# A hybrid decoder step on eight cores: early row loads behind another cast, the fold of w_a in three parts, squares and scalings at other places

### What does this kernel compute?

```python
h = rmsnorm(x) * g_mix                       # x: (2048, 1024) per core
u, q, f, v, og, ga, gb = split(h @ w_in)     # w_in: (1024, 4608)
pooled = trailing_means(u) - u               # 4 channel groups, windows 2/4/8/16
ya = ((pooled @ w_pool) * pool_scale) @ w_a  # w_pool: 4 blocks of 128x128; w_a: (512, 1024)
yb = (rmsnorm(hgrn2(q, f, v)) * silu(og)) @ w_b
x  = x + (sigmoid(ga) * ya + sigmoid(gb) * yb) @ w_out
x  = x + relu(rmsnorm(x) @ w_up)**2 @ w_down
```

### Which lines change?

Three edits. The early row loads are held back by the cast of ga0 instead of that of w_a, and no longer count as readers of w_a. The four folds of w_a, so far issued together, are issued in three parts, one unit apart, and the first half of each is written back by ScalarE, the second by VectorE. In groups 0 to 2 the squares (`pre`), the scalings (2.4 units later), the transposing DMAs and the loads that reuse their slots stand at other units; the first one or two tiles earlier, the third later; the scaling by `g_mix` of group 1 begins 1.5 units later.

```diff
 def fold_wa2(gg): ...
                 P.add("pe", ... h.matmul(ps[:, b, :], lhsT=wpb[...], rhs=wa[:, gg, half * 512:(half + 1) * 512], ...),
                       reads=r_wpb.bufs + [raw], writes=[b_ps[b]])
-                P.add("dve", ... h.tensor_copy(out=wa[:, gg, half * 512:(half + 1) * 512], in_=ps[:, b, :]), reads=[b_ps[b]], writes=[raw])
+                if half:
+                    P.add("dve", ... h.tensor_copy(out=wa[:, gg, half * 512:(half + 1) * 512], in_=ps[:, b, :]), reads=[b_ps[b]], writes=[raw])
+                else:
+                    act(wa[:, gg, 0:512], ps[:, b, :], AF.Copy, [b_ps[b]], [raw])
 def group(g): ...
-                    A(21.1 + 0.3 * t, lambda t=t: (..., early.update({t: xload(x_rows(1, t), 128, r_wa.bufs)})))
-                A(24.1, lambda: [fold_wa2(gg) for gg in range(4)])
+                    A(21.1 + 0.3 * t, lambda t=t: (..., early.update({t: xload(x_rows(1, t), 128, r_w[SLOT["ga0"]].bufs)})))
+                for t, gs in ((24.1, (0,)), (25.1, (1, 2)), (26.1, (3,))):
+                    A(t, lambda gs=gs: [fold_wa2(gg) for gg in gs])
 ...
-                for t, z in enumerate((0, 1, 2, 13 if g == 0 else 9.5)):
+                for t, z in enumerate((0, 1, 2, 10.5 if g == 0 else 8)):
                     if g > 0 or t == 3:
                         tl.later(z, lambda t=t: xl.update({t: xload(x_rows(g + 1, t), 128)}))
-                for t, z in enumerate((10, 13, 16, 19) if g == 0 else (7, 11, 14, 17)):
+                for t, z in enumerate((8, 11, 17, 19.5) if g == 0 else (5.5, 9, 12, 17)):
                     tl.later(z, lambda t=t: pre(t))
                     tl.later(z + 2.4, lambda t=t: rfin[t][0]())
                     tl.later(z + 3.6, lambda t=t: (..., rfin[t][1]()))
                 for k in range(8):
-                    tl.later(24.2 + 0.6 * k, lambda k=k: scale_rows(N, bN[0:4], gmix, k, 512))
-            for t, z in enumerate((16, 19, 22) if g == 0 else (13.5, 16.5, 19.5)):
+                    tl.later((25.7 if g == 0 else 24.2) + 0.6 * k, lambda k=k: scale_rows(N, bN[0:4], gmix, k, 512))
+            for t, z in enumerate((13.5, 19.5, 22) if g == 0 else (11.5, 14.5, 19.5)):
                 tl.later(z, lambda t=t: xi.update({t: xslice(xload(x_rows(g, t), 128))}))
```

More of the change, by code:

```diff
@@ L865, in fold_wa2 @@
                       reads=r_wpb.bufs + [raw], writes=[b_ps[b]])
-                P.add("dve", lambda h, half=half, b=b: h.tensor_copy(out=wa[:, gg, half * 512:(half + 1) * 512], in_=ps[:, b, :]), reads=[b_ps[b]], writes=[raw])
+                if half:
+                    P.add("dve", lambda h, half=half, b=b: h.tensor_copy(out=wa[:, gg, half * 512:(half + 1) * 512], in_=ps[:, b, :]), reads=[b_ps[b]], writes=[raw])
+                else:
+                    act(wa[:, gg, 0:512], ps[:, b, :], AF.Copy, [b_ps[b]], [raw])
         def scale_rows(X, bufs, w, k, n):
@@ L1069, in group @@
                 for t in range(3):
-                    A(21.1 + 0.3 * t, lambda t=t: ([activate(r) for r in r_x[1:3]] if t == 0 else None, early.update({t: xload(x_rows(1, t), 128, r_wa.bufs)})))
-                A(24.1, lambda: [fold_wa2(gg) for gg in range(4)])
+                    A(21.1 + 0.3 * t, lambda t=t: ([activate(r) for r in r_x[1:3]] if t == 0 else None, early.update({t: xload(x_rows(1, t), 128, r_w[SLOT["ga0"]].bufs)})))
+                for t, gs in ((24.1, (0,)), (25.1, (1, 2)), (26.1, (3,))):
+                    A(t, lambda gs=gs: [fold_wa2(gg) for gg in gs])
                 A(27.0, sample_pool)
```

### What does the profiler show before the change?

How to read it: one execution, slowest core, us unless ns; L and a number is a source line. 1 busy time by engine, 2 the same in 40 slices (tenths; PEclk the granted TensorE clock), 3 DMA queues, 4 the chain that set the end, 5 groups by cost and what they waited for, 6 DMA issues and landing times.

```text
span 908.1 us, 14934 instructions; the slowest of 8 cores (903.9 to 908.1 us)
## 1 busy us (share of the span) xinstructions
PE 868.5 (96%) x4904; PEld 451.7 (50%) x4985; DVE 418.1 (46%) x697; ACT 359.4 (40%) x635; POOL 121.1 (13%) x190
## 2 busy tenths in 40 slices
PE   4996999999999999999999999999999999999997
PEld 2664654454444444455444444444444444688443
DVE  4664554866577675854543213442143411343122
ACT  3752535666275735642233222332133322233222
POOL 4112320145002421143100000000000000000000
PEclk9997999999999999999999999999999999999999
DMA  9999954228504478996999151300520011200111
GB/s 172 166 172 193 164 131 141 90 75 206 189 1 129 126 176 205 184 135 93 198 213 189 25 140 56 85 1 1 140 93 1 1 41 53 74 1 2 37 60 71
DMA packets 85704, 95.95 MB, mean 106 GB/s; under 512 B 31965, under 2 KB 66397, under 8 KB 85612
## 3 DMA queue, kind: packets, MB, share of 16 engines
q1 hardware_dynamic: 61644, 64.57, 24.3%
q0 software_dynamic: 23984, 30.41, 23.4%
HBM read 92.35 MB, written 26.11 MB: 130 GB/s over the span
## 4 chain that ended last, share of the span: by engine, by line
PE 85%; DMA 4%; ACT 4%; issue 3%; DVE 3%; POOL 0%; SPq 0%; DVEq 0%; ACTq 0%; POOLq 0%
PE ps L591 47%; PE ps L1331 24%; PE ps L603 8%; ACT arena L569 3%; DMA arena<-xp 2%; PE ps L1036 1%; DMA arena<-w_in 1%; DVE arena L572 1%; DVE arena L672 1%; PE ps L888 0%; PE ps L767 0%; PE ps L1329 0%; PE ps L750 0%; PE ps L625 0%; PE ps L762 0%
## 5 line engine op out<-in xcount | busy, mean ns | idle before, releaser
L591 PE MATMUL ps<-arena 128*128 128x512 bf16 (+2 forms) x2678 | 490.3, 338 | 9.3 <-ACT arena L569 5.5
L591 PEld LDWEIGHTS ps<-arena 128*128 128x128 bf16 x2720 | 261.0, 98 | 212.8 <-issue 17.1
L569 ACT ACTIVATE arena<-ps 128x512 f32<-128x512 f32 (+7 forms) x328 | 191.1, 597 | 300.7 <-PE ps L591 216.2
L569 ACT ACTIVATE arena<-arena 128x1024 bf16<-128x1024 f32 (+6 forms) x234 | 152.4, 666 | 241.2 <-DVE arena L1345 168.9
L1331 PE MATMUL ps<-arena 128*128 128x512 bf16 x1003 | 220.6, 379 | 1.2 <-issue 0.2
L572 DVE TENSOR_TENSOR arena<-arena 128x512 bf16<-128x512 f32 (+6 forms) x214 | 145.8, 688 | 134.1 <-ACT arena L569 125.6
L1331 PEld LDWEIGHTS ps<-arena 128*128 128x128 bf16 x1024 | 100.0, 98 | 121.5 <-issue 1.3
L572 DVE TENSOR_TENSOR arena<-ps,arena 128x512 f32<-128x512 f32 (+5 forms) x151 | 103.6, 701 | 75.5 <-PE ps L591 27.6
L603 PE MATMUL ps<-arena 128*128 128x512 bf16 (+2 forms) x468 | 106.2, 379 | 1.8 <-DMA arena<-w_in 0.6
L1345 DVE SCALAR_TENSOR_TENSOR arena<-ps,arena 128x1024 f32<-128x1024 f32 (+2 forms) x18 | 22.0, 1222 | 152.8 <-PE ps L1331 138.2
L572 POOL TENSOR_TENSOR arena<-arena 128x512 f32<-128x512 bf16 (+7 forms) x78 | 76.4, 987 | 70.0 <-DMA arena<-sth 25.3
(11 more groups left out here) (97 smaller groups left out, 247.3 us busy)
## 6 DMA issues: line engine op xcount, KB each, us to landing
arena<-xp SPq DMA_DIRECT2D x32, 512.0 KB, 6.3
arena<-w_in POOLq DMA_DIRECT2D x9, 1024.0 KB, 21.2
x1d<-arena SPq DMA_DIRECT2D x16, 512.0 KB, 5.3
arena<-w_up POOLq DMA_DIRECT2D x8, 1024.0 KB, 10.9
arena<-x1d SPq DMA_DIRECT2D x16, 512.0 KB, 4.0
y_p<-arena SPq DMA_DIRECT2D x15, 512.0 KB, 2.9
arena<-w_down POOLq DMA_DIRECT2D x5, 1024.0 KB, 23.2
h2d<-arena SPq DMA_DIRECT2D x16, 256.0 KB, 4.7
```

Source lines behind the costliest of these rows:

```text
L569: P.add("act", lambda h: h.activation(out=out, in_=in_, func=func, **kw), reads=reads, writes=writes)
L591: i = h.matmul(ps[:, bb, 0:m], lhsT=wfn(k), rhs=rfn(k, c, m), start=(k == 0), stop=(k == K - 1))
```

### How long did it take before?

| what | before |
|---|---|
| time, median of three | 909.73 us |
| profiled execution, its own time | 909.63 us |
| its span (slowest core; the cores lie between 903.9 and 908.1) | 908.1 us |
| TensorE matmul busy, share of the span | 868.5 us, 96% |
| VectorE / ScalarE / GpSimd busy | 418.1 / 359.4 / 121.1 us |
| chain that ended last, shares | TensorE 85%, DMA 4%, ScalarE 4%, issue 3%, VectorE 3% |
| granted TensorE clock, mean from 60 to 80 us, and from 80 to 100 us | 0.83, 0.91 |
| granted TensorE clock, mean from 100 to 440 us in stretches of 20 us | 1.00 in each |
| TensorE matmul busy, 60 to 80 us | 12.99 of 20 us |
| DMA busy share in that stretch (shares add over queues) | 1.09 |

### Faster or slower?

Change in run time: -0.47%.

The changed kernel takes 906.0 us (median), the kernel before 910.01 us in the same comparison: a ratio of 0.9953, 95% interval 0.9938 to 0.9967. That is about 4 us, clear of noise, but less than half of what was forecast. The medians are over all runs, the ratios leave out executions in which one die ran at a lower clock, so that the two do not divide exactly.

The account below looks back on a forecast made before the run. TensorE, busy 96% of the span, was taken to bound the kernel; 6 + 0.5 + 3.2 - 1 + 2 = 10.7 us saved gave a forecast of 899.0 us, range 894.0 to 904.0 us.

Parts of the forecast that it names:

- The stall at the fold: At the fold's first write-back, TensorE's 5.98 us wait on the row loads goes once the loads are tied to ga0.
- 0.5 us of smaller waits: At the fold, about 0.5 us of smaller waits is returned besides the 5.98 us pause.
- 3.2 us of low clock: Behind the fold pause, 77.1 to about 83.6 us, some 6.5 us at about half speed shrinks by about 3.2 us.
- the 1 us that was to be paid for the write-backs: About 1 us subtracted for write-backs among ScalarE's sigmoids and for the last fold coming right before its first use.
- All on the path, since the later groups follow from this one.: From the fold onward, the whole summed gain of 10.7 us was claimed to shorten the kernel.
- The supply of weights: Casts, 32.7 us to land, keep their rate when TensorE comes 10 us earlier; may eat part; w_out has least room.
- The moves of squares and scalings: Act only on TensorE's waits for ScalarE, 4.9 us in ten pieces over four groups; given 2 us.
- The strongest way to the other side: Casts bind, TensorE stands at ga0, w_b or w_out, clock falls, moved squares stop ScalarE for late rows: about 912 us.

### Why was the prediction wrong?

It forecast 899.0 us (894 to 904) from 909.7, and the kernel came to 906.0 us. The direction and the first half of the mechanism were right; the sum was not.

**The main cause of the outcome.** The change freed 9.0 us at the fold, counted from the slowest core before to the slowest core after (6.4 us in the median of the cores), and up to 4.8 us were lost some 30 us later, in the same group, for the most part to a transposing DMA: from the start of the first product with w_a to the start of the output product it was 40.0 us on every core before and is up to 44.8 us after. TensorE runs earlier, but the casts of the weights do not: w_out landed at 113.7 us with the change and at 110.9 us before (the slowest core of each). The first transposing DMA, which was issued at 108.82 us as the casts ended, is issued at 96.23 us, in their midst. Its queue moved nothing until 99.2 us, then the row load that stands ahead of it, and from 102.6 us on the transpose, which while the cast went on got one packet of 0.25 KB for each 2 KB packet of the cast. It took 18.0 us instead of 5.8 us and landed at 114.2 us instead of 114.6 us: 12.6 us earlier in, 0.4 us earlier out. The squares of the third row tile reuse the buffer it still reads, ScalarE stood 6.35 us, TensorE 4.27 us behind it, and the granted clock fell to 0.62 and 0.52 in the 4 us behind that. When only this reuse was taken away (four buffers instead of two in group 0, the transposes as slow as before), the kernel took 901.36 us against 906.0 us; when the buffers were left and seven eighths of the w_out cast were taken out, the transposes landed in 4.4 and 5.2 us and the kernel took 901.5 us. Each side of the conflict, taken away alone, returns the same 4.5 us or so (ratios to the kernel before 0.9907 and 0.9906, against 0.9953 for the change). Without the conflict the kernel is thus inside the forecast range, 2.4 us above its middle.

**The stall at the fold (forecast: 6 us of wait, 0.5 us of smaller waits, 3.2 us of low clock).** Right. The first product with w_a starts at 80.14 us on the slowest core after, and at 89.14 us on the slowest core before: 9.0 us (8.6 us on the second of these cores alone), against a forecast of 9.7 us less the 1 us that was to be paid for the write-backs, 8.7 us (0.49, 0.38 and 0.4 us of waits are seen there). What was missed is that the rows read were those of the worst core: the eight cores of the kernel before stood 3.5 to 6.0 us at this place, and the median of the start moves by 6.4 us only (87.0 to 80.6 us), because the other cores had less to gain. Since the slowest core sets the time, the worst core was the right one to read, as long as no other wait picks another one.

**"All on the path, since the later groups follow from this one."** This is the step that failed. From the start of the first product with w_a to the start of the output product the kernel before took 40.0 us on every core, and the prediction carried these 40.0 us over unchanged. With the change they became 40.4 to 44.8 us, with the fold part of the change alone 45.7 to 49.1 us. The trace of the kernel before held the sign: the third tile's squares already waited there for the first transposing DMA (0.43 us on the slowest core, 0.2 to 1.7 us over the eight), so not much of what TensorE gained ahead of that place could come through unless the transpose landed earlier too, and it lands with the casts. After the change TensorE stands for as long as ScalarE waits there, less some 2 us. The recorded sum has no term for this wait. Behind that mark nothing changed: on the two slowest cores the rest took 779.0 us before (908.1 less 129.15) and 778.8 us after (903.7 less 124.91).

**The supply of weights.** The prediction named it, and asked whether TensorE would come to stand for a weight. It never did: no wait of TensorE for w_b or w_out is in the trace. The casts acted on another user of the DMA engines, and through a buffer, not through a weight. The question should have been what else goes over the DMA engines in the stretch, and who waits for that.

**The moves of squares and scalings (forecast: 2 us, out of TensorE's waits for ScalarE).** Right for the moves alone: they gave 1.7 us (908.12 against 909.8 us), of which 1.1 us lie between the two products named above, where TensorE's waits for ScalarE fall from 2.1 to 1.0 us on every core. What was missed is that they do not simply add to the fold. With the fold part they are worth more: without them the kernel took 911.08 us, no faster than before (ratio 1.0004, 0.9994 to 1.0015), with them 906.0 us. With them ScalarE waits 1.9 to 6.3 us for the transpose, without them 4.7 to 8.7 us, although it is issued 2 to 6 us later without them and lands at about the same times (111.5 to 114.8 and 111.2 to 115.0 us). That the third tile's squares stand one unit later in ScalarE's order fits this; no run moved them alone, so how the 5 us divide stays open. The moves do not lift TensorE's waits for ScalarE in the later groups to speak of: groups 1 to 3 together changed by under 0.6 us on core 5.

**The strongest way to the other side.** It had the casts bind and ScalarE be stopped "for rows that come late". ScalarE was stopped, but for a transpose that landed no earlier than before; the rows came in time, and no weight was waited for.

### What carries over to other kernels?

When a stall is taken out, everything behind it on that engine comes earlier, but transfers that run at their own rate do not; list the small transfers that will now fall under a large one, and the buffers that they hold, before carrying the next stretch over unchanged. A transfer of many small packets beside one of large packets can be slowed severalfold (here 81 packets in one us beside the cast and 876 alone), so ask how long a buffer must live at the slow rate. Look also for waits that are already there, however short, on the path behind the stall: the 0.43 us for the transpose was the sign that little could be gained ahead of it alone. Where a change gives less than its cause promised, compare a fixed mark at both ends of the stretch: here 9.0 us were gained at the first mark, and 4.2 us of them were left at the second.

### What did the runs show of the hardware beyond that?

While both had packets on the way, the two DMA queues shared the engines by packets and not by bytes so closely that neighbouring stretches of 0.8 us hold 67 and 67, 59 and 59, 68 and 70, 65 and 63 packets of the cast and the transpose. With the 4 KB packets of the row load in place of the transpose's it was 34 and 34 in one us, and then the row load had twice the bytes of the cast. The same row load of 512 KB, issued just ahead of a transpose, took 8.4 us beside the cast and 3.9 us without it.

The clock can also fall without a long pause, and not on every core that does the same work. With four buffers for the four row tiles, cores 0 and 4 both ran TensorE busy for 1.57 of 2 us from 78 to 80 us, in matmuls of few columns with short waits. On core 4 the granted clock was then 0.69 from 80 to 82 us and 0.50 from 82 to 84 us, the lower of its two levels (1.2 and 2.4 GHz), and four 128x512 matmuls took 1.91 us; on core 0 the clock stayed at 1.00 and they took 1.03 us. The same fall at this place is in the profiled execution of the change on 2 of the 8 cores, with the four buffers on 4, with one eighth of w_out on 1, and with the fold part alone on 7. With the four buffers it costs 1.3 to 1.7 us: from the first product with w_a to the output product the cores with it took 40.0 to 40.3 us, the others 38.7 us. What decides on which cores the clock falls is not shown.
